# Turning attention probabilities by a product with a scaled diagonal, and the gating shift as extra spatial products

## The chip, the cores and the metric

The kernel runs on the 8 cores of one Trainium2 chip. Every core computes 128 of the 1024 tokens, and the cores exchange nothing. The metric is the device time in microseconds of the slowest core.

## What is computed

A two-layer decoder trunk over 1024 positions of width 1024. The stage that matters here is the first layer's mixer: one input projection feeds a gated part (four groups of 128 channels) and a sparse attention with 8 heads in 2 key groups and three branches, each with its own softmax and its own gate.

```python
# gated part, per chunk of 128 positions
v = layer_norm(v, ln_g, ln_b)
s = einsum('gts,bcsgd->bctgd', tril(w_s), v) + b_s
a_out = u * s
# attention, per head, three branches: compressed, selected, sliding window
pc, ps, pw = softmax(lc), softmax(ls), softmax(lw)
o = g0 * (pc @ vc) + g1 * (ps @ vs) + g2 * (pw @ vw)
y = concat([a_out, o]) @ w_out
x = layer_norm(ALPHA * x + y);  x = layer_norm(ALPHA * x + swiglu(x))
```

A second layer (a convolution module and another SwiGLU) follows. Both feed-forward parts and the second layer are outside the change.

## The kernel before

Each core holds its 128 tokens and a halo of 32 earlier ones. Five programs, one for each engine, are written out in order and tied by semaphores; no planner orders anything. PE is TensorE, DVE is VectorE, ACT is ScalarE, POOL is GpSimd and SP issues the loads of the weights, each weight chunk of 512 KB being cut by ACT (L408) and DVE (L419) into a high and a low part.

The attention runs over ten units (`UNITS`): for each of the two key groups four heads on the 128 own tokens and one halo unit that holds four heads times 32 tokens. A unit's scores are a row of up to 1728 keys for each of 128 queries: 1024 selected, 640 sliding-window, 64 compressed (896, 640 and 64 in a halo unit). They make 14 key tiles in a main unit and 13 in a halo unit, the last of them 64 keys wide, and these are worked in four groups of up to four tiles. That is 138 tiles over the ten units, 128 full ones and 10 half ones.

Per unit the steps are:

- `logits` (PE, L722, L735, L736, L738): products of queries and keys into four PSUM banks.
- `adds` (DVE, L1389): scores plus bias into `probs`, with the row's extreme.
- `exps` (ACT, L1111): the exponentials in place, with the row sums into `den`.
- `scales` (DVE, L1396 and L1401): the reciprocals of the sums, and each branch's probabilities times reciprocal and gate, in place. Each signals `p_norm`.
- `turn_group` (PE, L749): after `p_norm`, each key tile of `probs` is transposed through the identity into a PSUM bank (two banks alternate).
- `turned` (ACT, L1121, L1123): the bank is copied to `probs_t`.
- `values` (PE, L763): values times turned probabilities, accumulated in one PSUM bank. Even tiles go to the upper, odd tiles to the lower 64 rows.
- `outs` (ACT L1131, DVE L1410), `out_hi`, `out_lo`: the two halves summed and cut into parts for the output projection.

PE's order is written by hand: `values` of a group, then `turn_group` of the group two further on, and after the second group of a unit the `logits` of the unit two further on. `scales(u + 1)` runs on DVE one unit ahead of `turn_group`'s use. In units 3 and 4 PE also runs `spatial` for a pair of gated groups (L706, L707) ahead of the second half of the logits. Its operand `v_gm` was normalised on DVE in units 1 and 2: L1445 subtracts the mean and scales, L1446 multiplies by `ln_g`, L1447 adds `ln_b`. In the last two units `stay_busy` adds small filler products (L524) between the groups.

After the last unit the output projection starts (`w_out`, L650 and L657). The buffers `late_raw`, in which the weights of the first feed-forward part land, lie over the keys. Their loads wait until the first column of `w_out` is done (`attention_over`).

Of the kernel before, what the change touches and what calls it, by code (L numbers as in the profile page):

```python
# [19 lines left out]
F32 = mybir.dt.float32  # L20
# [5 lines left out]
P = 128  # L26
# [9 lines left out]
HALO = 32  # L36
TM = SEQ // CORES
TX = TM + HALO
# [155 lines left out]
def build(nc, a):  # L194
    here = [(nc.sbuf_base + 63) // 64 * 64]

    def sb(name, shape, dt=F32, offset=None):
        size = int(np.prod(shape[1:])) * (2 if dt == BF16 else 4)
        if offset is None:
            offset = here[0]  # L200
            here[0] += (size + 31) // 32 * 32
        assert offset + size <= nc.sbuf_usable_end, (name, offset + size, nc.sbuf_usable_end)
        return nc.alloc_sbuf_tensor_at(name, shape, dt, offset=offset), offset, size
# [5 lines left out]
    ident = sb("ident", [P, P])[0]  # L209
# [11 lines left out]
    gm_gb, o, n = sb("gm_gb", [P, 2, A_WIDTH], F32, act_r_o)  # L221
    bs, o, n = sb("bs", [P, GROUPS, TX], F32, o + n)
    ws_t, o, n = sb("ws_t", [P, GROUPS, P], F32, o + n)
    assert o + n <= actb_o
    half, half_o, _ = sb("half", [P, 4, TX])
    o_odd, o, n = sb("o_odd", [DH, 2, P], F32, half_o)
    o_sum = sb("o_sum", [P, 2, P], F32, o + n)[0]
# [13 lines left out]
    inv = sb("inv", [P, 2, 3])[0]  # L241
# [7 lines left out]
    late_raw, o, n = sb("late_raw", [P, LATE_RAWS, CHUNK], F32, keys_o)  # L249
    late_hi, late_lo = [], []  # L250
    for at in range(LATE_SLOTS):
        t, o, n = sb(f"late_hi_{at}", [P, CHUNK], F32R, o + n)
        late_hi.append(t)
        t, o, n = sb(f"late_lo_{at}", [P, CHUNK], BF16, o + n)
        late_lo.append(t)
    late_end = o + n
    v_gm, vgm_o, _ = sb("v_gm", [P, 2, A_WIDTH])
# [8 lines left out]
    onehot, o, n1 = sb("onehot", [N_BUCKETS + 1, SEGS])  # L266
# [27 lines left out]
    probs = over("probs", [P, 2, SCORES])  # L294
# [19 lines left out]
    ps = nc.alloc_psum_tensor("ps", [P, 8, HALF], F32)  # L314

    def sem(*names):
        made = [nc.alloc_semaphore(n) for n in names]
        return made if len(made) > 1 else made[0]
# [11 lines left out]
    crs_act, crs_dve, ks_hi, ks_lo, vt_out, gv_act, gv_var, gv_sd, gv_rstd, gv_norm, half_ok = sem(  # L330
        "crs_act", "crs_dve", "ks_hi", "ks_lo", "vt_out", "gv_act", "gv_var", "gv_sd", "gv_rstd", "gv_norm", "half_ok")
# [176 lines left out]
    def tensor_program(pe):  # L508
# [86 lines left out]
        for t in range(KT):  # L595
            b = (5, 6, 0, 1, 2, 3, 4, 7)[t]
# [7 lines left out]
        for ty in range(2):  # L604
            b = CMP_BANK[ty]
            bank(b, (cmp_pre, 2 * ty + 2))
            for j in range(KT):
                last = nc.tensor.matmul(ps[:, b, 0:132], w1[:, ty, j, :],
                                        crs[:, ty, :, j:j + 65 * CMP_STRIDE + 1:CMP_STRIDE],
                                        start=(j == 0), stop=(j == KT - 1))  # L610
            last.then_inc(cmp_full, 1)
        cs = [chunks["gv", j] for j in range(4)]
        for n, t in enumerate((KT - 2, KT - 1)):
            b = (5, 6)[n]
# [6 lines left out]
                         start=True, stop=True).then_inc(kc_full, 1)  # L621
        bank(VC_BANK, (vc_out, 1))
        for kv in range(KV_HEADS):
            last = nc.tensor.matmul(ps[0:CMP, VC_BANK, kv * DH:(kv + 1) * DH], hid[:, 1, kv, :], w2[:, 1, :],
                                    start=True, stop=True)
# [74 lines left out]
        def spatial(pair):  # L700

            pe.wait_ge(gv_norm, 2)
            pe.wait_ge(ws_ok, 1)
            for n in range(2):
                g, out = 2 * pair + n, mix_ps[:, n, :]
                nc.tensor.matmul(out[:, 0:TM], v_gm[:, 1, g * P:(g + 1) * P], ws_t[:, g, :], start=True, stop=True)  # L706
                last = nc.tensor.matmul(out[:, TM:TX], v_gm[:, 0, g * P:(g + 1) * P], ws_t[:, g, 0:HALO],  # L707
                                        start=True, stop=True)
            last.then_inc(mix_full, 1)


# [30 lines left out]
        def turn_group(u, n):  # L742
            gi = 4 * u + n
            b = 4 + gi % 2
            tiles = groups(u)[n]
            bank(b, (pt_out, gi + 1))
            for j, (c0, w, branch, _) in enumerate(tiles):
                pe.wait_ge(p_norm, 3 * u + {"sel": 1, "win": 2, "cmp": 3}[branch])
                last = nc.tensor.transpose(ps[0:w, b, j * P:(j + 1) * P], probs[:, u % 2, c0:c0 + w], ident[:])  # L749
            last.then_inc(pt_full, 1)  # L750

        def values(u, n):
# [24 lines left out]
        for gi in range(4 * len(UNITS)):  # L777
            u, n = gi // 4, gi % 4
# [124 lines left out]
    for item in LINEAR:  # L903
# [3 lines left out]
        elif name.startswith("conv_") and name != "conv_out":  # L907
            n = STEP[item] - STEP["conv_gate", 0]
# [55 lines left out]
    def score_parts(u):  # L964

        kv, g = UNITS[u]
        flat = ps[:, 0:4, :].rearrange("p b c -> p (b c)")
        n = (5 * P + CMP) // 2
        w_ps = 3 * HALF - n
        tiles = bias_tiles(u)  # L970

        def by_tile(x):
            return x.rearrange("p (j c) -> p j c", c=P)
        if g is None:
            n_sel = SEQ - P
            return [(0, n_sel, by_tile(flat[:, 0:n_sel]), tiles),
                    (SEQ + CMP, 5 * P, by_tile(flat[:, w_ps + CMP:w_ps + CMP + 5 * P]), tiles[:, WIN_T0:]),
                    (SEQ, CMP, flat[:, w_ps:w_ps + CMP], nbias_hc[:, kv, :])]
        return [(0, SEQ, by_tile(flat[:, 0:SEQ]), tiles),
                (SEQ, 5 * P, by_tile(flat[:, w_ps:w_ps + 5 * P]), tiles[:, WIN_T0 + 1:]),  # L980
                (SEQ + 5 * P, CMP, flat[:, w_ps + 5 * P:w_ps + 5 * P + CMP], nbias_c[:, kv * G + g, :])]
# [302 lines left out]
    def vector_program(dve):  # L1284
# [8 lines left out]
        def dve_wait(ins):  # L1293

            dve.wait_ge(dve_step, mark(ins))
# [3 lines left out]
        for s in range(2):  # L1299
            for h in range(2):  # L1300
                u = 2 * s + h + 1
# [7 lines left out]
        for s in (2, 3):  # L1309
            for h in range(2):  # L1310
                n = HALF if s == 2 else WIN_TILES * P // 2
                dve.wait_ge(ks_hi, 4 * (s - 2) + 2 * h + 2)
                for kv in range(KV_HEADS):
                    src = ps[kv * DH:(kv + 1) * DH, ((2, 3), (4, 7))[s - 2][h], 0:n]
                    k_, cut = (ks, slice(h * n, (h + 1) * n)) if s == 2 else (kw, slice(CMP + h * n, CMP + (h + 1) * n))
                    last = nc.vector.tensor_tensor(k_[DH:P, kv, cut], src, k_[0:DH, kv, cut], ALU.subtract)
# [75 lines left out]
        def scales(u, *parts):  # L1392
            kv, g = UNITS[u]
            r = inv[:, u % 2, parts[0]:parts[-1] + 1]
            dve.wait_ge(p_exp, 3 * u + parts[-1] + 1)
            dve_wait(nc.vector.reciprocal(r, den[:, u % 2, parts[0]:parts[-1] + 1]))  # L1396
            gate = gates_h[:, kv, :] if g is None else gates_m[:, 3 * (kv * G + g):3 * (kv * G + g) + 3]
            for j in parts:
                c0, n = score_parts(u)[j][:2]
                part, of = probs[:, u % 2, c0:c0 + n], (1, 2, 0)[j]  # L1400
                nc.vector.tensor_scalar(part, part, inv[:, u % 2, j:j + 1], gate[:, of:of + 1], ALU.mult,  # L1401
                                        ALU.mult).then_inc(p_norm, 1)

        def outs(u):
# [26 lines left out]
        for u in range(len(UNITS)):  # L1431
            if u + 1 < len(UNITS):
                scales(u + 1, 0)
            if u > 1:
                out_lo(u - 2)
            if u:
                outs(u - 1)
            if u + 2 < len(UNITS):
                adds(u + 2, 0)
            if u == 1:  # L1440
                dve.wait_ge(gv_rstd, 1)
                dve.wait_ge(gm_in, 48)
            if u in (1, 2):
                x = v_gm[:, u - 1, :]
                dve_wait(nc.vector.tensor_scalar(x, x, v_mean[:, u - 1, 0:1], v_rstd[:, u - 1:u], ALU.subtract, ALU.mult))  # L1445
                dve_wait(nc.vector.tensor_tensor(x, x, gm_gb[:, 0, :], ALU.mult))  # L1446
                nc.vector.tensor_tensor(x, x, gm_gb[:, 1, :], ALU.add).then_inc(gv_norm, 1)  # L1447
            if u - 1 in MIX_HI_UNIT:
                pair = MIX_HI_UNIT.index(u - 1)
                x, cut = mix_f[:, 2 * pair:2 * pair + 2, :], slice(2 * pair, 2 * pair + 2)  # L1450
                dve.wait_ge(mix_hi, pair + 1)
                nc.vector.tensor_tensor(cat_r[:, cut, 1, :], x, cat_r[:, cut, 0, :], ALU.subtract).then_inc(mix_lo, 1)
                nc.vector.tensor_copy(cat_b[:, cut, :], x).then_inc(mix_lo, 1)
            if u - 1 in AT_UNIT:
                upto(after(("w_out", AT_UNIT.index(u - 1))), dve)
            if u + 1 < len(UNITS):
                scales(u + 1, 1, 2)
            if u + 2 < len(UNITS):
                adds(u + 2, 1, 2)
            if u in MIX_UNIT:  # L1460
                pair = MIX_UNIT.index(u)
                dve.wait_ge(mix_full, pair + 1)
                nc.vector.tensor_tensor(mix_f[:, 2 * pair:2 * pair + 2, :], mix_ps, bs[:, 2 * pair:2 * pair + 2, :],
                                        ALU.add).then_inc(mix_f_ok, 1)
                dve.wait_ge(u_act, GROUPS)
                dve.wait_ge(mix_f_ok, pair + 1)
                x = mix_f[:, 2 * pair:2 * pair + 2, :]
                nc.vector.tensor_tensor(x, x, u_f[:, 2 * pair:2 * pair + 2, :], ALU.mult).then_inc(mix_u, 1)
# [439 lines left out]
```

## Time and profile before

| what | us |
|---|---|
| median of 3 runs | 553.05 (552.54 to 561.66) |
| the profiled execution | 553.08 |
| its span on the slowest core (core 1) | 551.1 |
| spans of the eight cores | 546.2 to 551.1 |
| first turned tile to last value tile, core 1 | 128.7 to 192.3 |

The span of the page runs from the first to the last instruction of core 1. The 2 us between it and the execution's time lie around it. All eight cores run the same instructions, with clocks of 0.983 to 0.992. The page's busy shares of PE count a product from its start to the modelled end of its results, and products overlap in the array, so what a product costs in a dense row is read from the distance between starts, not from its duration.

### The profile page before, as it was taken

Reading aid. Unit: us, or ns where it says so; the run is one execution under the profiler, and the core shown is the slowest. Engines: PE = TensorE matmul, PEld = TensorE weight load, DVE = VectorE, ACT = ScalarE, POOL = GpSimd, SP = SyncE. Lnnn points to the kernel's source line nnn. Section 1 sums busy time; section 2 is a strip of 40 time slices with the busy share of each in tenths; the row PEclk is TensorE's granted clock in tenths of the full one; section 3 lists DMA queues with packets and bytes.
Section 4 is the critical chain, followed back from the end, with each engine's and each line's share of the span. In section 5 each row is a group of like instructions: output and inputs, shape, how many; then the busy total and the mean of one; then the engine's idle time right before and its main releaser. Section 6 shows DMA issues by size and latency. Waiting matters only on the chain.

```text
span 551.1 us, 12066 instructions; the slowest of 8 cores (546.2 to 551.1 us)
## 1 busy us (share of the span) xinstructions
PE 513.8 (93%) x4692; PEld 451.9 (82%) x4692; DVE 433.1 (79%) x811; ACT 376.4 (68%) x715; POOL 31.5 (6%) x85
## 2 busy tenths in 40 slices
PE   7999999969999997999999998999889889997994
PEld 6557898756676786999999997999879789996893
DVE  4753423558999788999997997899847899998795
ACT  4553324467888667899888675975648879988753
POOL 2110000151100001000000001100000100000000
PEclk9999999999999999999999999999999989999898
DMA  8980457589422069699998696477602099999951
GB/s 230 334 221 0 150 119 120 152 154 170 136 78 70 9 181 318 191 318 334 340 297 266 187 318 237 156 256 206 186 3 78 5 296 336 339 323 325 310 173 38
DMA packets 39844, 109.64 MB, mean 199 GB/s; under 512 B 3667, under 2 KB 14803, under 8 KB 39619
## 3 DMA queue, kind: packets, MB, share of 16 engines
q1 hardware_dynamic: 39040, 106.41, 63.4%
q0 software_dynamic: 640, 2.09, 1.8%
q8 instruction: 37, 0.61, 0.4%
q10 hardware_dynamic: 108, 0.38, 0.2%
q14 instruction: 19, 0.16, 0.1%
HBM read 108.26 MB, written 0.60 MB: 198 GB/s over the span
## 4 chain that ended last, share of the span: by engine, by line
PE 55%; DVE 23%; DMA 9%; issue 7%; ACT 6%; POOL 0%; ACTq 0%; SPq 0%; DVEq 0%
PE ps L650 19%; PE ps L657 9%; DVE w_lo L419 6%; PE ps L556 4%; DMA late_raw<-in_weights 4%; PE ps L584 4%; DVE late_lo L419 3%; PE ps L763 3%; PE ps L749 3%; DMA w_raw<-in_weights 3%; DVE tap_w L1478 2%; PE ps L566 2%; PE ps L590 2%; DMA onehot<-in_bucket_onehot 2%; ACT w_hi L408 1%
## 5 line engine op out<-in xcount | busy, mean ns | idle before, releaser
L419 DVE TENSOR_TENSOR w_lo<-w_raw,w_hi 128x1024 bf16<-128x1024 f32 x62 | 75.5, 1232 | 20.4 <-ACT w_hi L408 20.2
L408 ACT CAST w_hi<-w_raw 128x1024 fp32r<-128x1024 f32 (+1 forms) x64 | 65.2, 1033 | 8.9 <-DMA w_raw<-in_weights 8.5
L650 PE MATMUL ps<-act_r,w_hi 128*128 128x320 f32 (+1 forms) x336 | 60.2, 317 | 2.0 <-DVE q_f L1350 2.0
L419 DVE TENSOR_TENSOR w_lo<-late_raw,w_hi 128x1024 bf16<-128x1024 f32 x47 | 56.8, 1220 | 5.5 <-ACT w_hi L408 5.3
L650 PEld LDWEIGHTS ps<-act_r,w_hi 128*128 128x128 f32 (+1 forms) x336 | 49.7, 186 | 3.0 <-DVE q_f L1350 2.4
L408 ACT CAST w_hi<-late_raw 128x1024 fp32r<-128x1024 f32 x47 | 48.5, 1043 | 3.2 <-DMA late_raw<-in_weights 3.2
L419 DVE TENSOR_TENSOR late_lo<-late_raw,late_hi 128x1024 bf16<-128x1024 f32 x41 | 49.5, 1220 | 0.1
L408 ACT CAST late_hi<-late_raw 128x1024 fp32r<-128x1024 f32 x41 | 42.3, 1043 | 1.4 <-DMA late_raw<-in_weights 1.4
L650 PE MATMUL ps<-act_r,late_hi 128*128 128x320 f32 x216 | 40.3, 320 | 1.6 <-DVE act_r L1531 0.9
L419 DVE TENSOR_TENSOR late_lo<-w_raw,late_hi 128x1024 bf16<-128x1024 f32 x31 | 37.5, 1220 | 0.6 <-ACT late_hi L408 0.4
L650 PE MATMUL ps<-h_r,w_hi 128*128 128x320 f32 (+1 forms) x192 | 31.2, 302 | 4.6 <-ACT w_hi L408 3.6
L650 PEld LDWEIGHTS ps<-act_r,late_hi 128*128 128x128 f32 x216 | 32.3, 188 | 3.0 <-issue 1.6
L650 PE MATMUL ps<-act_r_m,w_hi 128*128 128x256 f32 x216 | 32.3, 291 | 1.5 <-DVE act_r_m L1521 1.1
L556 PE MATMUL ps<-x_r,w_hi 128*128 128x512 f32 (+1 forms) x128 | 30.8, 390 | 2.3 <-DVE x_r L415 1.7
L650 PE MATMUL ps<-act_r_m,late_hi 128*128 128x256 f32 x200 | 31.7, 299 | 1.1 <-DVE sum_f L1658 0.8
L556 PEld LDWEIGHTS ps<-x_r,w_hi 128*128 128x128 f32 x128 | 23.1, 188 | 10.8 <-DVE x_r L415 4.5
L408 ACT CAST late_hi<-w_raw 128x1024 fp32r<-128x1024 f32 x31 | 31.9, 1042 | 0.0
L650 PEld LDWEIGHTS ps<-h_r,w_hi 128*128 128x128 f32 x192 | 27.0, 188 | 5.6 <-ACT w_hi L408 4.3
L865 PE MATMUL ps<-rep,tap_w 128*64 128x128 f32 x512 | 29.7, 273 | 1.8 <-DVE conv_y L1607 1.8
L865 PEld LDWEIGHTS ps<-rep,tap_w 128*64 128x64 f32 x512 | 27.8, 136 | 2.9 <-issue 2.0
L657 PE MATMUL ps<-act_b,w_lo 128*128 128x160 bf16 (+1 forms) x336 | 29.5, 234 | 0.0
L650 PEld LDWEIGHTS ps<-act_r_m,w_hi 128*128 128x128 f32 x216 | 27.6, 190 | 2.0 <-issue 1.5
(248 smaller groups left out, 1109.7 us busy)
## 6 DMA issues: line engine op xcount, KB each, us to landing
w_raw<-in_weights SPq DMA_DIRECT2D x94, 512.0 KB, 6.7
late_raw<-in_weights SPq DMA_DIRECT2D x88, 512.0 KB, 6.7
nbias<-bias_scratch SPq DMA_DIRECT2D x6, 512.0 KB, 12.0
late_raw<-in_x_t SPq DMA_DIRECT2D x5, 512.0 KB, 14.4
w_raw<-in_x_t SPq DMA_DIRECT2D x3, 512.0 KB, 10.0
w<-in_w SPq DMA_DIRECT2D x1, 1024.0 KB, 19.1
nbias_late<-bias_scratch SPq DMA_DIRECT2D x2, 512.0 KB, 19.6
nbias<-bias_scratch SPq DMA_DIRECT2D x8, 112.0 KB, 10.4
```

Source lines behind the costliest of these rows:

```text
L408: nc.scalar.copy(out, raw).then_inc(hi_done, 1)
L419: e.tensor_tensor(lo_part(c, 0, c.cols), raw, hi_part(c, 0, c.cols), ALU.subtract).then_inc(c.lo[0], 1)
L556: nc.tensor.matmul(ps[:, banks[h], 0:n], hi_part(c, k * P, (k + 1) * P), x_r[:, x, k, t0 + h * n:t0 + (h + 1) * n], start=(k == 0 and x == ...
L566: last = nc.tensor.matmul(ps[:, banks[h], 0:n], lo_part(c, k * P, (k + 1) * P), x_b[:, k, t0 + h * n:t0 + (h + 1) * n], start=False, stop= ...
L584: nc.tensor.matmul(out, x_r[:, x, k, t * P:(t + 1) * P], hi_part(c, *cut), start=(k == 0 and x == 0), stop=False)
L590: last = nc.tensor.matmul(out, x_b[:, k, t * P:(t + 1) * P], lo_part(c, *cut), start=False, stop=(k == KT - 1))
L650: nc.tensor.matmul(ps[0:m, b, 0:2 * t], hi_part(c, o_, o_ + m), x(k)[0], start=(k == 0), stop=False)
L657: last = nc.tensor.matmul(ps[0:m, b, 0:t], lo_part(c, o_, o_ + m), x(k)[1], start=False, stop=(k == tiles - 1))
L749: last = nc.tensor.transpose(ps[0:w, b, j * P:(j + 1) * P], probs[:, u % 2, c0:c0 + w], ident[:])
L763: last = nc.tensor.matmul(ps[at % 2 * DH:(at % 2 + 1) * DH, b, 0:P], v, probs_t[0:w, gi % 3, j * P:(j + 1) * P], start=(at < 2), stop=(at ...
L865: last = nc.tensor.matmul(taps_sum(c)[g * BAND:(g + 1) * BAND], tap_w[:, c % TAP_SLOTS, g, j, :], rep[:, c, g, at:at + TM], start=(j == 0) ...
L1478: nc.vector.tensor_tensor(tap_w[:, c % TAP_SLOTS, g], tap_cols[:, c, g].unsqueeze(2).broadcast_to(shape), band[:].unsqueeze(1).broadcast_t ...
```

## The change

The probabilities are no longer scaled. DVE writes, for each branch, a 128x128 diagonal matrix `turn` that holds reciprocal times gate (the identity scaled by row), and PE takes an ordinary product of the tile of `probs` with this diagonal where it took a transpose. The pass that adds `ln_b` to `v_gm` on DVE goes away. PE instead multiplies the broadcast shift `gm_gb[:, 1]` by the same spatial weights into the same accumulators. Nothing else is touched.

```diff
+    turn, o, n = sb("turn", [P, 2, 3, P], F32, o + n)
...
+                shift_g = gm_gb[:, 1, g * P:(g + 1) * P]
-                nc.tensor.matmul(out[:, 0:TM], v_gm[:, 1, g * P:(g + 1) * P], ws_t[:, g, :], start=True, stop=True)
-                last = nc.tensor.matmul(out[:, TM:TX], v_gm[:, 0, g * P:(g + 1) * P], ws_t[:, g, 0:HALO],
-                                        start=True, stop=True)
+                nc.tensor.matmul(out[:, 0:TM], v_gm[:, 1, g * P:(g + 1) * P], ws_t[:, g, :], start=True, stop=False)
+                nc.tensor.matmul(out[:, 0:TM], shift_g, ws_t[:, g, :], start=False, stop=True)
+                nc.tensor.matmul(out[:, TM:TX], v_gm[:, 0, g * P:(g + 1) * P], ws_t[:, g, 0:HALO], start=True, stop=False)
+                last = nc.tensor.matmul(out[:, TM:TX], shift_g, ws_t[:, g, 0:HALO], start=False, stop=True)
...
-                last = nc.tensor.transpose(ps[0:w, b, j * P:(j + 1) * P], probs[:, u % 2, c0:c0 + w], ident[:])
+                scaled = turn[:, u % 2, {"sel": 0, "win": 1, "cmp": 2}[branch], :]
+                last = nc.tensor.matmul(ps[0:w, b, j * P:(j + 1) * P], probs[:, u % 2, c0:c0 + w], scaled, start=True, stop=True)
...
-                c0, n = score_parts(u)[j][:2]
-                part, of = probs[:, u % 2, c0:c0 + n], (1, 2, 0)[j]
-                nc.vector.tensor_scalar(part, part, inv[:, u % 2, j:j + 1], gate[:, of:of + 1], ALU.mult,
+                of = (1, 2, 0)[j]
+                nc.vector.tensor_scalar(turn[:, u % 2, j, :], ident[:], inv[:, u % 2, j:j + 1], gate[:, of:of + 1], ALU.mult,
                                         ALU.mult).then_inc(p_norm, 1)
...
-                dve_wait(nc.vector.tensor_tensor(x, x, gm_gb[:, 0, :], ALU.mult))
-                nc.vector.tensor_tensor(x, x, gm_gb[:, 1, :], ALU.add).then_inc(gv_norm, 1)
+                nc.vector.tensor_tensor(x, x, gm_gb[:, 0, :], ALU.mult).then_inc(gv_norm, 1)
```

## Rows read from the trace of the kernel before

**Rows 1.** The page: busy time and share of the span of three engines.

```profile
PE 513.8 (93%) x4692; PEld 451.9 (82%) x4692; DVE 433.1 (79%) x811; ACT 376.4 (68%) x715; POOL 31.5 (6%) x85
```

**Rows 2.** Stretches of the attention: busy us by engine, granted clock, DMA share, GB/s.

```profile
130.00:140.00 10.00, 9.89 (x81) 7.21 (x82) 7.13 (x21) 7.99 (x21) 0.65 (x2) 1.00 0.99 184
...
160.00:170.00 10.00, 10.00 (x85) 7.09 (x85) 9.61 (x24) 8.74 (x25) 0.00 (x0) 1.00 0.18 52
```

**Rows 3.** Timeline of PE, dense stretch: start, us, line, operation, count.

```profile
164.09 0.66 PE L749 MATMUL ps<-ident,probs 128*128 128x128 f32 x4
164.68 0.66 PE L763 MATMUL ps<-probs_t,v_sel_win 128*64 128x128 f32 x8
165.27 0.44 PE L749 MATMUL ps<-ident,probs 128*128 128x128 f32 x2
165.46 1.17 PE L722 MATMUL ps<-ks,qs_m 128*128 128x512 f32 x4
```

**Rows 4.** Timeline of PE, places where the distance between groups is longer.

```profile
142.75 0.66 PE L763 MATMUL ps<-probs_t,v_sel_win 128*64 128x128 f32 x8
143.90 0.63 PE L749 MATMUL ps<-ident,probs 128*128 128x128 f32 x4 [0.49 <-DVE probs L1401]
...
149.48 0.66 PE L763 MATMUL ps<-probs_t,v_sel_win 128*64 128x128 f32 x8
150.22 0.63 PE L749 MATMUL ps<-ident,probs 128*128 128x128 f32 x4
...
169.82 0.66 PE L763 MATMUL ps<-probs_t,v_sel_win 128*64 128x128 f32 x8
171.00 0.63 PE L749 MATMUL ps<-ident,probs 128*128 128x128 f32 x4 [0.53 <-DVE probs L1401]
```

**Rows 5.** The chain that ended last, at the attention's end: start, us, what.

```profile
191.97 0.37 PE ps L763 x2
192.36 0.27 ACT o_odd L1131
...
193.82 0.85 PE ps L650 x4
...
196.59 11.03 DMA late_raw<-in_weights
```

**Rows 6.** Timeline of SP after the attention.

```profile
195.27 3.51 SPq L468 DMA_DIRECT2D late_raw<-in_weights  x5
```

**Rows 7.** One line's instructions at a time: ns min/median/max, first and last start us, shapes.

```profile
L749 PE MATMUL ps<-ident,probs x138: 272/273/331, 128.7 to 190.5; 128*128 128x128 f32 x128, 128*64 128x128 f32 x10
...
L706 PE MATMUL ps<-ws_t,v_gm x8: 271/275/356, 152.6 to 160.2; 128*128 128x128 f32 x8
```

**Rows 8.** Timeline of PE's weight loads in the spatial products.

```profile
159.98 0.30 PEld L706 LDWEIGHTS ps<-ws_t,v_gm 128*128 128x128 f32 x2
160.20 0.30 PEld L707 LDWEIGHTS ps<-ws_t,v_gm 128*128 128x128 f32 x2
160.42 0.19 PEld L735 LDWEIGHTS ps<-kw,qs_m 128*128 128x128 f32 x1
```

**Rows 9.** Groups by line and shape, 118 to 195 us, DVE: busy us, mean ns.

```profile
L1401 DVE TENSOR_SCALAR probs<-probs,inv,gates_m 128x1024 f32<-128x1024 f32 x8 | 6.5, 814 | 0.3
...
L1401 DVE TENSOR_SCALAR probs<-probs,inv,gates_m 128x640 f32<-128x640 f32 x8 | 5.0, 629 | 0.3
...
L1401 DVE TENSOR_SCALAR probs<-probs,inv,gates_m 128x64 f32<-128x64 f32 x8 | 2.5, 308 | 0.0
...
L1447 DVE TENSOR_TENSOR v_gm<-v_gm,gm_gb 128x512 f32<-128x512 f32 x2 | 1.5, 770 | 0.1
```

**Rows 10.** Timeline of PE at the attention's start.

```profile
128.72 1.06 PE L749 MATMUL ps<-ident,probs 128*128 128x128 f32 x8 [0.99 <-DVE probs L1401]
130.11 0.66 PE L763 MATMUL ps<-probs_t,v_sel_win 128*64 128x128 f32 x8 [0.33 <-ACT probs_t L1121]
```

More of the change, by code:

```diff
@@ L224, in build @@
     assert o + n <= actb_o
+    turn, o, n = sb("turn", [P, 2, 3, P], F32, o + n)
+    assert o + n <= here[0]
     half, half_o, _ = sb("half", [P, 4, TX])
```

## The prediction

> **What bounds the kernel now.** I read the page's shares first, then the attention in stretches, and then the timeline of PE alone, because the first two can't settle which engine sets the pace.
>
> The page gives PE 93% of the span and DVE 79% [rows 1]. In the attention the shares move closer: 9.9 to 10.0 of 10 us for PE, 7.1 to 9.6 for DVE and 8.0 to 8.7 for ACT, all at full granted clock [rows 2]. The change gives work to PE and takes it from DVE, so everything depends on which of the two paces this stage. Busy time overstates PE, since a product of 0.27 us [rows 7] is followed by the next before it ends.
>
> Distances between starts decide it. In a dense stretch four transposes take 0.59 us up to the next group (164.09 to 164.68), the eight passes of four value tiles 0.59 us (164.68 to 165.27), and two transposes 0.19 us up to the logits [rows 3]. Nearly the whole attention consists of these same distances. The places where a group of eight value passes takes longer are few: 1.15 us at 142.75, 0.74 at 149.48 and 1.18 at 169.82, which is 0.56, 0.15 and 0.59 us above 0.59, 1.3 us in all [rows 4]. Two of them name DVE's scaling as what PE waited for. So PE sets the pace for about 62 of the 64 us, and DVE at 9.6 of 10 us just about keeps up.
>
> What follows the attention hangs on its end. The last value pass leads through ACT and DVE to the first product of the output projection at 193.82 [rows 5]. The loads of the next part's weights start at 195.27, once the first column of that projection is done [rows 6], and the chain after that is a transfer of such a weight, 11.03 us from 196.59 [rows 5]. No weight is fetched earlier if DVE is idle sooner, so each microsecond at the attention's end is one at the kernel's end.
>
> **What the transposes become.** There are 128 full and 10 half tiles, and each transpose is one instruction of PE [rows 7]. An ordinary product of these f32 operands is two: four calls of L706 leave eight instructions of the same shape, 128 stationary columns and 128 moving ones [rows 7]. Their price is read from the weight loads, where two loads take 0.22 us (159.98 to 160.20, 160.20 to 160.42), even where the moving side has only 32 columns, as at L707 [rows 8]. So a pass with 128 stationary columns costs 0.11 us, the loads set it, and a full tile takes 0.22 us where its transpose took 0.11. That is 0.11 us more per tile; with the unrounded two-load distance of 0.223 us, 0.112. Full tiles: 128 x 0.112 = 14.3 us.
>
> A half tile loads 64 columns. Its added pass costs between 0.055 us (half of 0.11) and 0.11 us. I take 0.08: 10 x 0.08 = 0.8 us.
>
> The bounds of a pass come from the nearest rows. Below: the value passes, with 64 stationary columns and the switch to the next group included, take 0.59 / 8 = 0.073 us. Above: a transposed tile with its share of the switch takes 0.59 / 4 = 0.147 us [rows 3]. I stay at 0.11 because L706 has exactly the new shape. Ends for the 138 tiles: 10.1 and 20.3 us.
>
> The Trainium skill speaks against the edit: "Perfetto Trace Analysis", section "Transposes", asks that a logical transpose stay a transpose and not a standard matmul, since it skips the arithmetic. Rows 7 and 8 agree as far as they go, one instruction against two.
>
> **The spatial products.** Each of the two calls gets four more products, each of two passes: 16 passes in all. They load 128 columns, so 16 x 0.11 = 1.8 us. They stand in PE's order ahead of the second half of the logits, and nothing hides them.
>
> **What DVE gives back.** A main unit's scaling takes 814 + 629 + 308 ns [rows 9]. The three new writes are 128 columns wide. Between the row of 64 columns (308 ns) and that of 640 (629 ns) a straight line gives 308 + 64 x 0.56 = 344 ns, 1.03 us for three. That saves 0.72 us per unit and about 7 us over ten, and the shift's two passes of 0.77 us [rows 9] another 1.5 us. None of it shortens PE's row. It counts only where PE waited for DVE: the 1.3 us of rows 4, which vanish anyway once PE needs 1.5 us more per unit (14 tiles x 0.11) than it did. If the waits stayed the result would be 1.3 us later.
>
> ACT's copies and exponentials are unchanged in number and size. At 8.7 of 10 us [rows 2] they fit more easily into longer units. No DMA is added, and neither SP's nor POOL's queue is touched. No new wait is added either: the products wait for the same `p_norm`, which now comes earlier.
>
> **The start.** The first turned tile waits for the scaling of 1024 columns, which ends at 128.7 [rows 10]. Its replacement is about 0.47 us shorter. The first two groups, eight tiles, then cost 0.9 us more. But the first values at 130.11 waited for ACT's copy of the first group [rows 10]. That copy now begins 0.47 earlier by DVE and 0.45 later by PE, so at the same time, and the second group's passes end by then. The whole 0.9 us is covered, by the earlier start and by the wait that was there. Without that cover it would be 0.9 us more.
>
> **The sum.** 14.3 + 0.8 + 1.8 = 16.9 us of PE work, less 1.3 (waits absorbed) and 0.9 (start), is 14.7 us. The profiled execution took 553.08 us around its span of 551.1, so its span goes to 565.8 and its time to 567.8. The median of the runs shown is 553.05, practically the same, so I predict 567.7 us, 2.7% slower.
>
> **Rivals.**
>
> - Cheaper passes or cheaper switches. Between a value group's last pass and the next transpose lie 0.20 us (0.59, less the group's 0.66 without the last pass's 0.27), and there are 40 turned groups. If an ordinary product can follow after 0.11 instead, 40 x 0.09 = 3.6 us come back: 564.1. With the lower price of a pass, 0.073, the sum is 10.1 + 1.6 + (-2.2) = 9.5 us: 562.5. For it speaks that some loads are pulled forward (two transposes take only 0.19 us up to the logits). Against it, L706's loads stand evenly at 0.11. Chance 0.13.
> - A dearer product. The waits stay and the switches lengthen: 17 to 20 us, 570 to 573. Chance 0.10.
> - A much dearer product. If an f32 product costs four times its transpose, each full tile takes 0.44 us and not 0.22, which adds 128 x 0.22 = 28 us to the forecast: 596. Four passes' worth is not what L706 shows with two loads in 0.22 us [rows 8]. Chance 0.02. The rule behind it is the Trainium skill's "TensorE: Matmul & The Clock Gate", section "Terms", which calls the transpose mode four times faster for FP32.
> - The other side: DVE paces the stage, and PE's dense rows are only work that spreads to fill it. Place: DVE's scaling ahead of the turned groups, 9.61 of 10 us busy between 160 and 170 [rows 2], and the two waits that name it [rows 4]. Then the 8.5 us that DVE saves would come back: 544.5. It decides only if the added pass is nearly free. PE's 1.8 us of spatial passes must be paid too, and all waits found are 1.3 + 0.9 us, so it breaks even at (2.2 - 1.8) / 138 = 0.003 us per tile. Against it stands every distance of rows 3. Chance 0.04.
> - The forecast, between 564.5 and 570: 0.71.
>
> **How the numbers follow.** The range of 562.5 to 571.5 holds the forecast, nearly all of the cheaper case and half of the dearer one. Over 2% slower means above 564.1 us, about what a measurement can tell from no change. That holds for the forecast, for both dearer cases and for a quarter of the cheaper one: 0.86. Within 2%: the rest of the cheaper case and a part of the other side, 0.11. Faster by over 2%: 0.03.
>
> **What the profile after would show.** Right: L749 with 276 instructions instead of 138; 1.03 us from the first instruction of a turned group to the values; PE's distances free of waits for DVE; DVE busy some 8.5 us less; the attention's last value pass near 207 us; the load of `late_raw` as much later. Wrong: one instruction per turned tile; a switch of other length between the kinds of groups; a period set by ACT's copies; a start of the first values that moves; a feed-forward part whose length differs from before.

## The result, and the profile of the changed kernel

| | before | changed |
|---|---|---|
| median, us | 553.13 (4 runs) | 573.5 (573.12 to 576.28, 4 runs) |
| ratio, 95% interval | | 1.0383 (1.0342 to 1.0424) |
| profiled execution, us | 553.08 | 573.67 |
| span of the slowest core | 551.1 | 571.9 (core 2) |
| attention stage, median of the cores | 63.1 | 83.5 |
| after the attention, mean of the cores | 358.2 | 358.5 |

The changed kernel is 20.4 us slower. The forecast of 567.7 had the direction and the place right and was 5.8 us short, outside its range. The ratios here and below leave out executions in a slower state that the chip sometimes falls into, as the one of 561.66 us before. By "attention stage" I mean from here on the time from the start of the first turned tile to the start of the last value product, taken from the trace core by core. In the changed kernel it lies between 83.48 and 83.49 us on all eight cores: the trace of core 2 names no wait of TensorE inside it, and e4 below shows that VectorE doesn't set it.

The page's busy rows, core 2 (before: [rows 1]):

```profile
PE 536.5 (94%) x4843; PEld 474.6 (83%) x4846; DVE 423.9 (74%) x809; ACT 377.0 (66%) x715; POOL 30.6 (5%) x85
```

VectorE is 9.2 us less busy and TensorE 22.7 us more. The stretches of the attention show where (before: [rows 2]; columns as there):

```profile
160.00:170.00 10.00, 10.00 (x83) 8.10 (x81) 5.97 (x17) 6.02 (x14) 0.00 (x0) 1.00 0.18 55
180.00:190.00 10.00, 10.00 (x77) 7.56 (x76) 7.03 (x22) 6.40 (x15) 0.00 (x0) 1.00 0.20 54
```

Between 160 and 170 us VectorE falls from 9.6 to 6.0 of 10 us and ScalarE from 8.7 to 6.0, since each unit now lasts longer. TensorE is full, and its granted clock is 1.00 as before.

The lines of the turned tiles and of the diagonals, ns min/median/max (before: [rows 7, 9]):

```profile
L754 PE MATMUL ps<-turn,probs x276: 272/275/377, 126.5 to 208.4; 128*128 128x128 f32 x128, 128*64 128x128 f32 x10
```

```profile
L1405 DVE TENSOR_SCALAR turn<-ident,inv,gates_m x24: 340/345/348, 126.0 to 196.8; 128x128 f32<-128x128 f32 x24
```

There are 276 instructions where there were 138, and a diagonal takes 345 ns (estimated: 344). The timeline of TensorE in one unit, whose distances are the main reading (before: [rows 3]):

```profile
188.99 1.16 PE L754 MATMUL ps<-turn,probs 128*128 128x128 f32 x8
190.07 0.66 PE L768 MATMUL ps<-probs_t,v_sel_win 128*64 128x128 f32 x8
190.66 1.16 PE L754 MATMUL ps<-turn,probs 128*128 128x128 f32 x8
191.75 0.66 PE L768 MATMUL ps<-probs_t,v_sel_win 128*64 128x128 f32 x8
192.34 0.85 PE L754 MATMUL ps<-turn,probs 128*128 128x128 f32 x4
193.12 0.51 PE L726 MATMUL ps<-ks,qs_h 128*128 128x512 f32 x1
```

A group of four tiles takes 1.09 us up to the values (190.66 to 191.75) where it took 0.59. The value groups are unchanged at 0.59. The last group, one full and one half tile, takes 0.78 us up to the logits (192.34 to 193.12) where it took 0.19. That second figure is what the forecast missed most: two more passes should have cost 0.19 us, and the group grew by 0.59.

The start and the end of the attention, from the timelines of TensorE and of SP (before: [rows 5, 6, 10]):

```profile
126.54 2.02 PE L754 MATMUL ps<-turn,probs 128*128 128x128 f32 x16 [1.00 <-DVE turn L1405]
128.49 0.66 PE L768 MATMUL ps<-probs_t,v_sel_win 128*64 128x128 f32 x8
```

```profile
213.23 2.89 SPq L470 DMA_DIRECT2D late_raw<-in_weights  x5
```

The first values start 1.95 us after the first turned tile (before: 1.39), and the first turned tile starts 0.4 us earlier in the mean of the cores (126.99 against 127.35). That mean alone shows little: in e1, whose code is the same up to there, it is 127.73. The local distance does show it. From the start of the reciprocal ahead of the first scaling to the first turned tile it is 1.16 us before and 0.69 now, in the median of the cores. The loads of the next part moved with the attention's end, and what follows takes as long as it did.

### The profile page after: what moved, and what is told of

It reads as the page before. It is cut to its first block, busy times and chain, and to the rows that moved or that the text cites. A ratio compares the mean times of both kernels' runs of the same rounds, so it can differ in the third digit from the quotient of the medians.

```text
span 571.9 us, 12369 instructions; the slowest of 8 cores (565.9 to 571.9 us)
## 1 busy us (share of the span) xinstructions
PE 536.5 (94%) x4843; PEld 474.6 (83%) x4846; DVE 423.9 (74%) x809; ACT 377.0 (66%) x715; POOL 30.6 (5%) x85
## 4 chain that ended last, share of the span: by engine, by line
PE 60%; DVE 20%; DMA 8%; issue 5%; ACT 5%; SPq 0%; POOL 0%; ACTq 0%; DVEq 0%
PE ps L652 19%; PE ps L659 9%; PE ps L754 7%; DVE w_lo L421 5%; DMA w_raw<-in_weights 5%; PE ps L768 4%; PE ps L558 4%; PE ps L586 4%; DVE late_lo L421 3%; DVE tap_w L1481 2%; PE ps L568 2%; DMA late_raw<-in_weights 2%; PE ps L592 2%; PE ps L726 2%; DMA onehot<-in_bucket_onehot 2%
## 5 line engine op out<-in xcount | busy, mean ns | idle before, releaser
L754 PE MATMUL ps<-turn,probs 128*128 128x128 f32 (+1 forms) x276 | 42.0, 290 | 1.0 <-DVE turn L1405 1.0
L754 PEld LDWEIGHTS ps<-turn,probs 128*128 128x128 f32 (+1 forms) x276 | 33.4, 187 | 8.4 <-issue 5.9
L1126 ACT COPY probs_t<-ps 128x512 f32<-128x512 f32 (+1 forms) x38 | 19.7, 519 | 30.2 <-PE ps L754 30.1
L870 PE MATMUL ps<-rep,tap_w 128*64 128x128 f32 x512 | 31.4, 282 | 1.9 <-DVE conv_y L1610 1.9
L870 PEld LDWEIGHTS ps<-rep,tap_w 128*64 128x64 f32 x512 | 29.5, 142 | 2.9 <-issue 2.0
```

The lines of the kernel that those rows point to most:

```text
L754: last = nc.tensor.matmul(ps[0:w, b, j * P:(j + 1) * P], probs[:, u % 2, c0:c0 + w], scaled, start=True, stop=True)
L870: last = nc.tensor.matmul(taps_sum(c)[g * BAND:(g + 1) * BAND], tap_w[:, c % TAP_SLOTS, g, j, :], rep[:, c, g, at:at + TM], start=(j == 0) ...
L1126: last = nc.scalar.copy(probs_t[:, gi % 3, 0:full * P], ps[:, 4 + gi % 2, 0:full * P])
```

## The experiments

Each was read in two ways: as a time against the kernel before on the same chip, and as the length of the attention stage, whose spread over the cores is 0.3 us before and some hundredths of a microsecond in most of the others. The stage settles differences that the times, with intervals of plus or minus 0.2 to 0.6%, can't. What follows the attention, which no edit touches, lies between 357.0 and 359.6 us in the profiled executions (means of the cores), so a time can be off its stage by 1 or 2 us for no reason in the edit.

| run | ratio to before (95%) | stage, us |
|---|---|---|
| kernel before | 1 | 63.12 |
| changed kernel | 1.0383 (1.0342 to 1.0424) | 83.49 |
| e1, changed without the shift's products | 1.0336 (1.0294 to 1.0378) | 81.70 |
| e2, before with the shift's products alone | 1.0057 (1.0025 to 1.0088) | 64.50 |
| e3, changed, half tiles transposed | 1.0271 (1.0231 to 1.0311) | 79.66 |
| e4, changed, VectorE scales as before | 1.0343 (1.0293 to 1.0393) | 83.48 |
| e5, before with VectorE's work of the changed kernel | 0.9972 (0.9951 to 0.9992) | 62.03 |
| e6, before, half tiles by the product | 1.0060 (1.0028 to 1.0092) | 66.37 |
| e7, changed, half tiles load 128 columns | 1.0332 (1.0277 to 1.0388) | 80.97 |
| e8, before, values and turned groups in another order | 1.0017 (0.9992 to 1.0042) | 62.47 |
| e9, before, selected branch by the product | 1.0149 (1.0125 to 1.0174) | 71.42 |
| e10, e8 with the shift on GpSimd | 0.9979 (0.9964 to 0.9995) | 62.57 |

**Does VectorE's relief count?** The rival in which VectorE paces the stage was tested from both sides. e4 gives VectorE its old scaling back and leaves TensorE the changed kernel's work:

```diff
-                scaled = turn[:, u % 2, {"sel": 0, "win": 1, "cmp": 2}[branch], :]
-                last = nc.tensor.matmul(ps[0:w, b, j * P:(j + 1) * P], probs[:, u % 2, c0:c0 + w], scaled, start=True, stop=True)
+                last = nc.tensor.matmul(ps[0:w, b, j * P:(j + 1) * P], probs[:, u % 2, c0:c0 + w], ident[:], start=True, stop=True)
...
-                of = (1, 2, 0)[j]
-                nc.vector.tensor_scalar(turn[:, u % 2, j, :], ident[:], inv[:, u % 2, j:j + 1], gate[:, of:of + 1], ALU.mult,
+                c0, n = score_parts(u)[j][:2]
+                part, of = probs[:, u % 2, c0:c0 + n], (1, 2, 0)[j]
+                nc.vector.tensor_scalar(part, part, inv[:, u % 2, j:j + 1], gate[:, of:of + 1], ALU.mult,
```

> The changed kernel with VectorE scaling the probabilities as before and the product taken with the plain identity, so TensorE's work is that of the changed kernel and VectorE's scaling that of the one before. Theory, TensorE alone paces: stage 83.3 us, start 0.5 us later, about 574.0. Rival, what VectorE gave back hid a part of the cost: 7 us more, about 580.

Measured: stage 83.48 us against 83.49, median 573.83. Some 7 us of VectorE's work came back and the stage did not move.

e5 is the mirror image: TensorE's work of the kernel before, VectorE's work of the changed one. It leaves the factors and the gating shift out of the result, so it is a measurement and not a usable kernel. Against the changed kernel, whose added spatial products are gone too:

```diff
...
-                scaled = turn[:, u % 2, {"sel": 0, "win": 1, "cmp": 2}[branch], :]
-                last = nc.tensor.matmul(ps[0:w, b, j * P:(j + 1) * P], probs[:, u % 2, c0:c0 + w], scaled, start=True, stop=True)
+                last = nc.tensor.transpose(ps[0:w, b, j * P:(j + 1) * P], probs[:, u % 2, c0:c0 + w], ident[:])
```

> VectorE as in the changed kernel (small diagonals, no shift pass), TensorE as before (plain transposes, no added spatial products). The factors of reciprocal and gate and the gating shift are left out of the result. Theory: VectorE's 8.5 us less are worth only the waits found, 1.3 to 1.5 us in the stage (61.8 us) and 0.5 at the start, 551.2. Rival, VectorE paces: about 544.5.

Measured: stage 62.03 us, 1.1 less than before, and a ratio of 0.9972 (0.9951 to 0.9992), which is 1.5 us of 553.2. This is all that these 8.5 us of relief buy in this kernel. The rival that ends on the other side falls.

**The gating shift.** e1 undoes it in the changed kernel and e2 does it alone. The edit of e1 against the changed kernel:

```diff
...
-                nc.tensor.matmul(out[:, 0:TM], shift_g, ws_t[:, g, :], start=False, stop=True)
...
-                last = nc.tensor.matmul(out[:, TM:TX], shift_g, ws_t[:, g, 0:HALO], start=False, stop=True)
...
-                nc.vector.tensor_tensor(x, x, gm_gb[:, 0, :], ALU.mult).then_inc(gv_norm, 1)
+                dve_wait(nc.vector.tensor_tensor(x, x, gm_gb[:, 0, :], ALU.mult))
+                nc.vector.tensor_tensor(x, x, gm_gb[:, 1, :], ALU.add).then_inc(gv_norm, 1)
```

> The changed kernel with the gating shift back on VectorE (its pass of 0.77 us twice) and the eight added spatial products gone. The attention, from the first turned tile to the last value product, takes 83.3 us in the changed kernel and 63.2 us before. Theory, TensorE alone paces it: the 16 spatial passes of 0.11 us go, 81.5 us, and the time falls by 1.8 us to 571.7. Rival, VectorE's relief counts: the two passes that return cost 1.5 us, so the stage stays near 83.0.

> The kernel before with only the gating shift moved to the spatial products. Theory: 16 passes of 0.11 us add 1.8 us to TensorE, the 1.5 us less on VectorE take back at most the wait of 0.56 us near 142 us: stage 64.4 us, time 554.3. Rival, the shift pass held the stage up: no change or a gain of up to 1.5 us.

Measured: 83.49 - 81.70 = 1.79 us in the changed kernel, for 16 passes 0.112 us each, and 64.50 - 63.12 = 1.38 us alone. The 0.4 us between them are waits that VectorE's missing pass gives back: in e2's trace the value groups take 0.46 us less up to the turned ones than before, in sum over the stage, and the turned groups 0.05 us more. Both stages come out within 0.2 us of the theory. The time of e2, 557.06 with a ratio of 1.0057, is some 2 us above what its stage explains, but the lower end of its interval, 1.0025, is 1.4 us and meets it.

**The half tile.** e3 keeps the half tile of 64 keys scaled and transposed. e6 does only the half tiles by the product. The edit of e3 against the changed kernel:

```diff
+                if branch == "cmp":
+                    last = nc.tensor.transpose(ps[0:w, b, j * P:(j + 1) * P], probs[:, u % 2, c0:c0 + w], ident[:])
+                    continue
...
+                out, src = (part, part) if j == 2 else (turn[:, u % 2, j, :], ident[:])
...
```

> The changed kernel, but the half tile of 64 keys is scaled on VectorE and transposed as before, and only the 128 full tiles are turned by the product. Theory, a product with 64 stationary columns makes TensorE switch twice by about 0.2 us on either side, which a transpose doesn't: some 0.4 us a unit go, the stage takes 79.3 us and the time is about 569.5. Rival, only the second pass costs: 10 x 0.08 us go, 82.5 us and 572.7.

> The kernel before, where only the ten half tiles of 64 keys are turned by the product with the scaled diagonal; the 128 full tiles are scaled and transposed as before. Theory, the switches around a product with 64 stationary columns: some 0.4 us a unit more, stage 63.2 to about 66.5 us, less what VectorE's shorter waits give, time near 556. Rival, only the second pass: 10 x 0.08 us, 63.9 us, no change that shows.

Measured: e3's stage is 79.66 us, 3.83 us less than the changed kernel's, and e6's 66.37, 3.25 us more than before. Ten second passes at the forecast's 0.08 us explain 0.8 of that. The last group of a unit in e3's and in e6's timeline of TensorE:

```profile
156.31 0.49 PE L757 MATMUL ps<-turn,probs 128*128 128x128 f32 x2
156.63 0.27 PE L754 MATMUL ps<-ident,probs 128*64 128x128 f32 x1
156.66 0.71 PE L726 MATMUL ps<-ks,qs_m 128*128 128x512 f32 x2
```

```profile
153.34 0.33 PE L752 MATMUL ps<-ident,probs 128*128 128x128 f32 x1
153.59 0.43 PE L755 MATMUL ps<-turn,probs 128*64 128x128 f32 x2
153.96 0.50 PE L724 MATMUL ps<-ks,qs_m 128*128 128x512 f32 x1
```

With a transposed half tile (e3) the logits start 0.03 us after it. With the product (e6) the half tile starts 0.25 us after the full one and the logits 0.36 us after it. So the product of 64 stationary columns pays on both sides, and the transpose of 64 columns on neither.

Is it the ordinary product or its width? e7 lets the half tile load 128 columns, the upper 64 of which nobody reads:

```diff
-    probs = over("probs", [P, 2, SCORES])
+    probs = over("probs", [P, 2, SCORES + P - CMP])
...
-                last = nc.tensor.matmul(ps[0:w, b, j * P:(j + 1) * P], probs[:, u % 2, c0:c0 + w], scaled, start=True, stop=True)
+                last = nc.tensor.matmul(ps[:, b, j * P:(j + 1) * P], probs[:, u % 2, c0:c0 + P], scaled, start=True, stop=True)
...
+        nc.vector.memset(probs[:, :, SCORES:], 0.0)
```

> The changed kernel, but the half tile's product loads 128 columns, its 64 and 64 that no one reads afterwards. Theory, the width of 64 columns makes the switches: the pair of tiles takes about 0.55 us up to the logits and not 0.78, so the stage takes 81.3 us although more columns are loaded, time near 571.5. Rival, the ordinary product is what delays the logits whatever its width, or the loads alone cost: 83.3 to 83.9 us.

Measured: stage 80.97 us, 2.5 us shorter although it loads twice the columns. Its timeline has the last group in 0.47 us up to the logits, where the changed kernel has 0.78:

```profile
154.69 0.71 PE L754 MATMUL ps<-turn,probs 128*128 128x128 f32 x4
155.16 0.48 PE L726 MATMUL ps<-ks,qs_m 128*128 128x512 f32 x1
```

The width of 64 is the cause. One more place of the changed kernel says what the width does. In a halo unit the last group is a half tile alone, and it follows a group of value products, whose stationary operand has 64 columns too:

```profile
165.58 0.66 PE L768 MATMUL ps<-probs_t,v_sel_win 128*64 128x128 f32 x8
166.07 0.38 PE L754 MATMUL ps<-turn,probs 128*64 128x128 f32 x2
```

Its product starts 0.49 us after the first value pass, where the half tile's transpose in the kernel before (157.99 to 158.58) and every full tile start 0.59 us after it. Counted from the last value pass that is 0.10 us and not 0.20. So it is a change between 64 and 128 stationary columns that costs, and two ordinary products of 64 in a row don't pay it.

The Trainium skill has a mechanism that fits, in "TensorEngine Tiling (Array Packing)", section "Key Properties": a change of the tiling mode drains TensorE. The trace agrees with it, about 0.2 us at each change (from the last pass's start to the next kind's). That the half tile's product works in a column tile, as the value products do, and its transpose doesn't is inferred from these distances. No record names the mode.

**The full tiles.** e9 uses the product for the selected branch alone, so that groups of full tiles are measured without the half tile. VectorE writes a diagonal for that branch alone.

```diff
+                if branch != "sel":
+                    last = nc.tensor.transpose(ps[0:w, b, j * P:(j + 1) * P], probs[:, u % 2, c0:c0 + w], ident[:])
+                    continue
...
```

> The kernel before, where only the tiles of the selected branch are turned by the product (8 full tiles in a main unit, 7 in a halo unit, 78 in all); the other two branches are scaled and transposed as before and the gating shift is on VectorE. Theory, as the changed kernel's trace has it: a full group of four costs 0.50 us more, 0.45 for its four passes and 0.055 once for its first, the three tiles in a halo unit's second group 0.39, the first two groups together 0.56, waits of 1.1 us absorbed: 14 x 0.50 + 2 x 0.50 + 2 x 0.39 + 0.56 - 1.1 = 8.2 us, stage 71.3 us, time about 561. Rival, 0.112 us a tile and nothing else: 70 x 0.112 + 0.56 - 1.1 = 7.3 us, 70.4 us.

Measured: 71.42 us, 0.1 from the sum with 0.50 us per group and 1.0 from the flat 0.112 us per tile. Both kinds of group stand in its timeline of TensorE:

```profile
135.22 1.16 PE L755 MATMUL ps<-turn,probs 128*128 128x128 f32 x8
136.31 0.66 PE L769 MATMUL ps<-probs_t,v_sel_win 128*64 128x128 f32 x8
136.90 0.66 PE L752 MATMUL ps<-ident,probs 128*128 128x128 f32 x4
137.48 0.66 PE L769 MATMUL ps<-probs_t,v_sel_win 128*64 128x128 f32 x8
```

1.09 us (135.22 to 136.31) against 0.58 (136.90 to 137.48) in one kernel. Four added passes of 0.112 are 0.45, and 0.055 is left. In the unrounded starts it lies at the group's head: after a value group the second weight load follows the first by 0.058 us if they are transposes and by 0.108 if they are products.

**Fewer changes between the kinds.** If changes between the kinds cost time, fewer of them should gain some in the kernel before. e8 puts the values of the second group ahead of the turned third group:

```diff
             values(u, n)
-            if gi + 2 < 4 * len(UNITS):
+            if n == 1:
+                turn_group(u, 2)
+                turn_group(u, 3)
+            elif n > 1 and gi + 2 < 4 * len(UNITS):
                 turn_group((gi + 2) // 4, (gi + 2) % 4)
```

> The kernel before, where in every unit the value products of the second group come ahead of the turned third group, so that two value groups follow each other and then two turned groups: one change between the two kinds fewer in each direction. Theory, each change costs TensorE about 0.2 us less what a following pass takes: 0.2 to 0.3 us a unit, the stage 61 us, time 551. Rival, the values of the second group then wait for ScalarE's copy and give it back: no change.

Measured: stage 62.47 us, 0.65 less, a third of what was hoped, and a time that doesn't show it. The sixteen value passes now take 1.33 us (156.83 to 158.16), where twice 0.59 are 1.18. The trace names the rival's wait, for ScalarE's copy (the second block is of the weight loads):

```profile
156.83 1.40 PE L763 MATMUL ps<-probs_t,v_sel_win 128*64 128x128 f32 x16
158.16 0.77 PE L749 MATMUL ps<-ident,probs 128*128 128x128 f32 x5
```

```profile
157.57 0.42 PEld L763 LDWEIGHTS ps<-probs_t,v_sel_win 128*64 128x64 f32 x8 [0.33 <-ACT probs_t L1124]
```

In seven of the units 0.36 us lie between the two value groups, where value passes inside a group follow each other after 0.10. These 7 x 0.26 = 1.8 us are about what is missing from the 61 us that were hoped for.

e10 adds the shift on GpSimd to it:

```diff
...
-                dve_wait(nc.vector.tensor_tensor(x, x, gm_gb[:, 0, :], ALU.mult))
-                nc.vector.tensor_tensor(x, x, gm_gb[:, 1, :], ALU.add).then_inc(gv_norm, 1)
+                nc.vector.tensor_tensor(x, x, gm_gb[:, 0, :], ALU.mult).then_inc(gv_mul, 1)
...
+        for n in range(2):
+            x = v_gm[:, n, :]
+            pool.wait_ge(gv_mul, n + 1)
+            nc.gpsimd.tensor_tensor(x, x, gm_gb[:, 1, :], ALU.add).then_inc(gv_norm, 1)
```

> The kernel before with two edits that take work from neither the result nor TensorE's count: the order of the second group's values and the third turned group as in the earlier run (stage 0.65 us shorter), and the gating shift added on GpSimd instead of VectorE. Theory: without the shift VectorE's waits shrink by 0.4 us, as the run with the shift alone showed, so the stage takes 62.0 us and the time falls by about 1 us to 552. Rival: GpSimd's pass ends after the spatial products want it, or slows VectorE; stage 62.5 us or more, no gain.

Measured: stage 62.57 us, no shorter than e8's and on four cores 0.2 to 0.3 us longer, and a ratio of 0.9979 (0.9964 to 0.9995), just clear of one. The stage doesn't explain that, since e8 has the same stage with a ratio of 1.0017. So e10 is at best a few tenths of a per cent faster, and which of its edits does it, if any, isn't shown.

## Why the prediction was wrong

- **TensorE paces the attention: right.** All eight cores take 83.48 to 83.49 us, and e4 shows that 7 us of VectorE's work weigh nothing.
- **VectorE's relief is worth the waits alone: right.** Forecast 1.3 us, measured 1.1 (e5). The waits were read on core 1, whose stage of 63.34 us is 0.2 longer than the median.
- **The spatial products: right.** Forecast 1.8 us, measured 1.79 (e1).
- **The attention's end moves the kernel's end one to one: right.** 358.2 us after it before, 358.5 now.
- **The start: nearly.** The first turned tile comes 0.47 us earlier after the reciprocal (1.16 to 0.69 us), as forecast. The first values follow it 0.56 us later than before, 0.1 more than assumed.
- **Two instructions for one, 0.11 us a pass in a dense row: right** as far as it goes, and e1 measures it again. With it falls the rival of a fourfold price: a full tile takes 0.22 us in the row where its transpose took 0.11.
- **The half tiles: the step that failed.** "Its added pass costs between 0.055 us (half of 0.11) and 0.11 us." The ten groups that hold them grew by 4.9 us in all, where the forecast had 1.7: 0.8 for the half tiles and 0.9 for the full tiles beside them. (The 4.9 us are net of the 0.2 us that the value groups ahead of the two lone half tiles gave back.) By the unrounded starts, the missing 3.2 us are three things. About 2.1 are the changes on both sides of the product of 64 columns, 0.205 us from the full tile where a pass takes 0.112 and 0.202 us to the logits where the transpose had 0.028. About 0.7 are the added pass itself, which took 0.16 us in the main units, beyond the upper bound of 0.11, and 0.11 in the halo units. About 0.4 are the full tiles, at the group's head as below. e3, e6 and e7 show the whole, and the halo units the change alone. The sign was there to be read: value products of 64 columns stood 0.20 us from what came next, while the half tile's transpose stood 0.03 us from the logits. The prediction used these 0.20 us only as a possible gain.
- **Full groups of four: undersized.** 28 of them (without the first two) at 0.448 us forecast and 0.502 measured: 1.5 us more, nearly all of it at the group's head (e9). Why is open.

The stage was forecast to grow by 14.7 + 0.5 = 15.2 us, the half microsecond being the earlier start, and grew by 20.4. The pieces found are 3.2 (half tiles), 1.5 (group heads), 0.1 (start), 0.2 (waits worth 1.1 and not 1.3), and 0.2 for the logits after a turned group, which take 1.04 us instead of 1.02 seven times. Together they are 5.2 us. The range failed for the same reason. The rival of a dearer product, 570 to 573 us by longer switches and waits that stay, came nearest: the switches did lengthen around the half tile, the waits didn't stay, and it had a chance of 0.10. The upper bound of a pass, 0.147 us, would have given 573, but I had closed the range at 571.5 on the strength of L706. That row has the full tile's shape and says nothing of the half one.

## What to carry to other kernels

Before work moves from a busy engine to the one that paces the stage, read the distance between starts there: relief elsewhere is worth only the waits in that row, here 1.1 of 8.5 us. Price each shape of a new operation by itself, with what it does to its neighbours. The odd small tile at the end of a group cost more than its size said, and padding it to full width was faster. A transpose that becomes a product of f32 is two passes for one.

## What the runs showed of the hardware

- A product with 64 stationary columns among products of 128 stands about 0.2 us from its neighbour at each side (e6, changed kernel). A transpose of the same 64 columns doesn't: logits follow it after 0.03 us (e3). Behind value products, of 64 columns too, the half tile's product starts after 0.10 us and not 0.20. Loading 128 columns in place of 64 shortened the group from 0.78 to 0.47 us.
- At the head of a group after value products, two loads of transposes lie 0.058 us apart and two loads of products 0.108. Why is open.
- In the changed kernel, where TensorE never waits in the stage, its length is the same on eight cores within 0.01 us.
